# Routed experts: issuing the next expert's weight loads before the landing of the one ahead is awaited

## The diff under test

In the loop over the experts that fill the ring again, SP issues both transfers of an expert (gate and up, then down), and after that waits for the gate and up of the expert ahead of it, passes that on, waits for that expert's down, and passes that on. Before, it waited for the same expert's gate and up at the end of the turn, and for the down of the expert ahead between the two loads. The signal for the gate and up of the last expert of the first ring filling moves into the loop, and the one for the last expert behind it.

```diff
             sp.wait_ge(dn_slot[2], 16)
             sp.sem_inc(dn_ready, 1)
-            sp.wait_ge(gu_slot[RING - 1], 64)
-            sp.sem_inc(gu_ready, 1)
             with sp.Fori(1, NE // RING) as g:
                 for s in range(RING):
 
                     last_of = ...
                     sp.wait_ge(gu_mm, last_of + 1)
                     load_gate_up(g, s)
-
-                    if s == 0:
-                        sp.wait_ge(dn_slot[RING - 1], g * 16)
-                    else:
-                        sp.wait_ge(dn_slot[s - 1], g * 16 + 16)
-                    sp.sem_inc(dn_ready, 1)
                     sp.wait_ge(dn_mm, last_of + 1)
                     load_down(g, s)
 
-                    sp.wait_ge(gu_slot[s], g * 64 + 64)
+
+                    before, turn = (RING - 1, g) if s == 0 else (s - 1, g + 1)
+                    sp.wait_ge(gu_slot[before], turn * 64)
                     sp.sem_inc(gu_ready, 1)
+                    sp.wait_ge(dn_slot[before], turn * 16)
+                    sp.sem_inc(dn_ready, 1)
+            sp.wait_ge(gu_slot[RING - 1], 64 * NE // RING)
+            sp.sem_inc(gu_ready, 1)
             sp.wait_ge(dn_slot[RING - 1], 16 * NE // RING)
             sp.sem_inc(dn_ready, 1)
```

## What the kernel has to compute

```python
def swiglu(h, wg, wu, wd):
    return (jax.nn.silu(h @ wg) * (h @ wu)) @ wd

# in routed_moe: tokens are sorted by expert and padded to blocks of 128
def expert_block(args):
    xblk, e = args
    return swiglu(xblk, w_gate[e], w_up[e], w_down[e])

yb = lax.map(expert_block, (xb, block_e))
y = jnp.zeros((N + 1, D), jnp.float32).at[tok_buf].add(
    yb.reshape(P, D).astype(jnp.float32) * w_buf[:, None])
```

## The kernel as it stood

| what | value |
|---|---|
| time, median of 3 runs | 1,443.96 us (1,442.45 to 1,444.2) |
| profiled execution, its own time | 1,442.53 us |
| its span | 1,440.7 us |
| TensorE busy, whole span | 1,308.5 us (91%) |
| TensorE busy, 600 to 1,100 us, in steps of 100 us | 93.89, 95.67, 95.90, 97.43, 96.97 us: 479.84 of 500 |
| TensorE busy, 1,100 to 1,200 and 1,200 to 1,300 us | 99.75 and 98.70 us |
| DMA share, 600 to 1,100 us, in steps of 100 us | 0.95, 0.96, 0.98, 0.95, 0.97 |
| granted TensorE clock, 600 to 1,300 us | 1.00 of full speed in every step |
| start of the down products (L1831) of successive tiles in the chain of waits | 911.32, 920.98, 930.64, 940.30 us: every 9.66 us |
| gate, up and down issues, median issue to landing | 5.9, 8.9 and 11.3 us |

### One profiled run, no edit

How to read it: one execution, slowest core, us unless ns; L and a number is a source line. 1 busy time by engine, 2 the same in 40 slices (tenths; PEclk the granted TensorE clock), 3 DMA queues, 4 the chain that set the end, 5 groups by cost and what they waited for, 6 DMA issues and landing times.

```text
span 1440.7 us, 25978 instructions
## 1 busy us (share of the span) xinstructions
PE 1308.5 (91%) x5744; PEld 910.1 (63%) x5745; DVE 897.5 (62%) x1401; ACT 739.7 (51%) x1061; POOL 530.8 (37%) x360
## 2 busy tenths in 40 slices
PE   4999997899998999999999999998999999999950
PEld 2557654445446777676676667776777777777730
DVE  3576566817886646666566665576666456677616
ACT  4200006724335345666666665676666456676623
POOL 1100000013666422444454444554455445455430
PEclk9999998999999999999999999999999999999975
DMA  9944504042221647999999999999999888989966
GB/s 352 328 141 146 162 1 122 1 161 88 88 81 48 230 136 240 335 291 325 326 292 301 319 318 317 302 284 319 302 327 314 229 219 267 292 312 326 280 163 220
DMA packets 119337, 335.17 MB, mean 233 GB/s; under 512 B 26353, under 2 KB 30549, under 8 KB 118020
## 3 DMA queue, kind: packets, MB, share of 16 engines
q1 hardware_dynamic: 80360, 279.40, 54.3%
q0 software_dynamic: 38656, 55.16, 17.4%
q10 hardware_dynamic: 284, 0.16, 0.1%
HBM read 306.64 MB, written 62.32 MB: 256 GB/s over the span
## 4 chain that ended last, share of the span: by engine, by line
PE 47%; DMA 27%; DVE 11%; SPq 6%; issue 5%; ACT 3%; POOL 1%; DVEq 1%; ACTq 0%; POOLq 0%
DMA raw<-in_w_up_dram 23%; PE ps L1731 8%; PE ps L1733 8%; PE ps L1732 8%; PE ps L1590 5%; PE ps L1831 5%; SPq L593 3%; PE ps L1684 3%; PE ps L1811 3%; DMA arena<-in_w_ada_dram 3%; DVE arena L1207 1%; SPq L661 1%; PE ps L1595 1%; PE ps L1563 1%; POOL arena L766 1%
## 5 line engine op out<-in xcount | busy, mean ns | idle before, releaser
L796 POOL DMA_INDIRECT y_acc<-arena,idxs x166 | 316.3, 1905 | 353.0 <-DMA y_acc<-arena,idxs 211.3
L499 DVE TENSOR_TENSOR lo_ring<-raw,hi_gate_up (+1 forms) x128 | 287.6, 2289 | 149.4 <-ACT hi_gate_up L998 147.2
L998 ACT ACTIVATE hi_gate_up<-raw (+1 forms) x128 | 238.2, 1909 | 107.7 <-SPq L675 78.2
L1731 PE MATMUL ps<-hi_gate_up,xTh 128*128 x664 | 266.2, 401 | 8.2 <-DVE xTl L1431 5.6
L1732 PE MATMUL ps<-lo_ring,xTh 128*128 x664 | 259.2, 390 | 0.0
L1733 PE MATMUL ps<-hi_gate_up,xTl 128*128 x664 | 259.1, 390 | 0.0
L1831 PE MATMUL ps<-raw,aT 128*128 x332 | 158.8, 601 | 9.1 <-ACT aTh L1058 9.0
L1731 PEld LDWEIGHTS ps<-hi_gate_up,xTh 128*128 128x128 f32 x664 | 124.8, 188 | 38.1 <-issue 14.8
L1733 PEld LDWEIGHTS ps<-hi_gate_up,xTl 128*128 128x128 f32 x664 | 124.7, 188 | 25.1
L1732 PEld LDWEIGHTS ps<-lo_ring,xTh 128*128 128x128 f32 x664 | 124.8, 188 | 24.4
L787 POOL DMA_INDIRECT arena<-h_rows,idxg x86 | 95.3, 1108 | 111.5 <-DVE idxg L1440 82.9
(11 more groups left out here) (256 smaller groups left out, 1908.0 us busy)
## 6 DMA issues: line engine op xcount, KB each, us to landing
raw<-in_w_gate_dram SPq DMA_DIRECT2D x128, 512.0 KB, 5.9
raw<-in_w_up_dram SPq DMA_DIRECT2D x128, 512.0 KB, 8.9
raw<-in_w_down_dram SPq DMA_DIRECT2D x64, 1024.0 KB, 11.3
arena<-in_w_ada_dram SPq DMA_DIRECT2D x32, 512.0 KB, 7.2
arena<-in_x_prompt_dram SPq DMA_DIRECT2D x16, 512.0 KB, 4.7
arena<-in_w_ada_dram SPq DMA_DIRECT2D x8, 1024.0 KB, 20.4
x_rows<-arena SPq DMA_DIRECT2D x8, 512.0 KB, 2.9
h_rows<-arena SPq DMA_DIRECT2D x8, 512.0 KB, 2.6
```

Of the source, the lines that this page charges most:

```text
L499: return eng.tensor_tensor(lo_of(e, m), raw_of(e, m), hi_of(e, m).bitcast(F32), ALU.subtract)
L796: pool.indirect_dma_start(out=y_acc[h], out_offset=bass.IndirectOffsetOnAxis(ap=idxs[b][:, 0:1], axis=0), in_=yw[b][:, HALF[h]], in_offset ...
L998: act.activation(hi_of(e, m), raw_of(e, m), ACT.Copy).then_inc(round_gu, 1)
L1731: pe.matmul(out, at_h[:, k, :], w_h, start=first, stop=False)
```

## Expected

The prediction took TensorE to set the routed experts' pace, 9.66 us a tile. A late-signal loss of 15 to 18 us, less 5 us from earlier weights, gave +11 us: 1,455 us, range 1,437 to 1,472.

## On the chip

The edit cost 0.78% of the run time.

| | kernel before | changed kernel |
|---|---|---|
| median of 5 runs | 1,444.2 us (1,442.45 to 1,447.13) | 1,454.34 us (1,452.31 to 1,460.72) |
| ratio to before, 95% interval | 1 | 1.0078 (1.0054 to 1.0102) |
| profiled execution: span | 1,440.7 us | 1,453.1 us |

The changed kernel is slower by 10.1 us, the difference of the medians. The changed kernel is two lines shorter ahead of these lines: L996 after is L998 before, L1729 is L1731. L669 after is where gate and up are passed on (L675 before), L671 where down is.

What follows compares the result with a forecast made beforehand.

Steps and rivals of the forecast that it cites:

- That the signal stands behind the last down product, and hits the rounding after a single-tile expert: SP passes expert e on only after issuing e+1's loads, whose down load waits for e-3's last down product; some 45 tiles.
- That it comes 1.4 us later: ScalarE's rounding after a single-tile expert starts at about 934.4 instead of 932.99, counting some 0.65 us for issue and signal.
- That the next products start 0.8 us late for a single tile, since ScalarE works for 8.1 of 9.66 us: ScalarE has little slack per tile, so the next tile's products start about 0.8 us late after a single-tile expert.
- That about half of 36 us (45 tiles at 0.8 us) falls together with stalls that exist, and 15 to 18 us remain: Over the routed stage, half of at most 36 us coincides with existing stalls or is caught up by double tiles.
- That the deeper queue gives 5 us back: In the routed stage, queueing one more expert brings data only a little earlier, DMA engines being 95 to 98% busy.
- That earlier weights could give back 20 us at most, the idle time of TensorE between 600 and 1,100 us: In the routed stage TensorE is busy 479.84 of 500 us, so earlier weights can return at most the remaining 20.
- The way to the other side, two queued experts with a late signal that ScalarE absorbs, about 1,434 us: Queue runs dry between experts; two queued remove most landing stalls, ScalarE's slack absorbs the signal; faster by over 0.2%: 0.25.

## Review

### Why the prediction was right

The forecast was slower, 1,455 us; 1,454.34 us was measured. The main cause of the loss is the place of the signal in SP's program: a landing of gate and up is passed on only after the next expert's down load is issued, and that load waits for a down product. With that signal moved ahead of this wait, and the gate and up loads queued as deep as in the changed kernel, the kernel took 1,436.98 us: 17.4 us less than the changed kernel, and 7.4 us less than the kernel before, measured beside it. In that kernel the down load also waits for the landing of gate and up of the expert ahead. The late signal alone, put into the kernel before without a deeper queue, made the same stretch of 18 late tiles take 185.9 us instead of 176.5 and 175.4 us, and the whole 1,483.2 us.

- **That the signal stands behind the last down product, and hits the rounding after a single-tile expert:** right. SP's wait for the product ahead of a down load grew from 107.2 us in 24 times to 466.7 us in 61. Rounding, which had begun some 1.9 us behind the start of a tile's down products where nothing held it up, began 4.1 to 4.5 us behind it in 42 of 62 cases; some 45 were forecast from 83 tiles for 64 experts.
- **That it comes 1.4 us later:** short. It came about 2.3 us later, 1.9 against 4.1 to 4.5 us. The tile that the sum was taken from had begun to round later than most, 2.51 us behind the start of its down products, with 1.29 us of issue ahead of it.
- **That the next products start 0.8 us late for a single tile, since ScalarE works for 8.1 of 9.66 us:** about right in size, partly by luck. In runs of single tiles the changed kernel took some 9.82 and 11.25 us in turn, or 10.0 to 10.8 us each: on average 10.5 us, against 9.66 us, so 0.9 us a tile. But 1.4 us of delay would fit into the 1.5 us that the forecast's sum leaves ScalarE; the 0.8 us was not worked out. The delay was too short and the share of it that is lost too large (0.8 of 1.4, measured some 0.9 of 2.3), and the two errors cancel. Nor is ScalarE the engine that hands it on, as is told below. (0.8 and 0.4 us for the transposed activations and SiLU don't stand in the rows named; the trace before has 0.38 and 0.39 us for the two copies and 0.39 us.)
- **That about half of 36 us (45 tiles at 0.8 us) falls together with stalls that exist, and 15 to 18 us remain:** the size was right, 17.4 us by the kernel with the signal in time. The half was a guess, and where it falls was not told: in the first 63 tiles of the stage the kernel before waited for landings just as long, so nothing was lost against it (641.8 and 642.0 us after, 647.8 and 643.8 us before; 639.2 us with the signal in time). In the 18 behind them the weights had been in time, and there the signal cost 12 to 15 us (188.1 and 190.4 us against 176.5 and 175.4 us). Some 2 us of that in one trace and 4 us in the other is a term that the forecast didn't have: TensorE's granted clock, 1.00 in the rest of these tiles, was 0.50 for 3.4 us once in the one trace and twice in the other.
- **That the deeper queue gives 5 us back:** 7.4 us, by the same kernel. (The wait for landings is the queue's longest in total, 390.1 us; the longest single wait in those rows, 11.4 us, was for a down product.)
- **That earlier weights could give back 20 us at most, the idle time of TensorE between 600 and 1,100 us:** this step was wrong, though it changed nothing in the sum. The first 63 tiles of the kernel before took 647.8 us where 63 times 9.66 us is 608.6 us, so 39.2 us over, and 34.4 us of that lies between 600 and 1,100 us. The profile models how long a matmul takes, and the busy share hides part of such stalls; the distance between the same instruction of successive tiles shows them.
- **The way to the other side, two queued experts with a late signal that ScalarE absorbs, about 1,434 us:** it didn't come, but the queue's part of it is real. With the signal in time the kernel took 1,436.98 us.

That ScalarE doesn't work around the delay is seen in its order: in one tile late in the changed kernel, scaling of the last output could have started at 1,332.1 us, when its down product had ended, and started at 1,336.66 us, behind the rounding that waited for the signal. The Trainium skill, in "PSUM — Partial Sum Buffer", section "Engine vs sequencer instructions", says that ScalarE's queue is a strict FIFO; the trace agrees, by that 4.5 us.

How the delay then reaches TensorE can be read from the trace. VectorE writes the low parts of gate and up (4.49 us) behind the rounding, and the low part of the activations behind these. In that tile the latter was ready 1.46 us after the down products had begun, in the kernel before 0.54 us ahead of them. TensorE's own sequencer waits for it before it issues the split down products, and reads two table entries for the next tile only behind them. In the changed kernel these reads began at 1,331.74 us, as the last down product began, and TensorE stood idle for 1.21 us until the next transposes at 1,333.34 us; in the kernel before the same reads ran behind products that were still queued, and no idle time shows. Such idle time adds up to 18.9 us in 23 cases in the changed kernel (the longest 1.9 us), 8.5 us in 16 before, 8.0 us in 13 with the signal in time; in 22 of the 23 the transposes begin 0.06 us after the sequencer has ended its work on the second read. TensorE waited directly for ScalarE's activations for 1.0 us, once. The Trainium skill, in "DMA: Bandwidth & Descriptors", section "Latency and other measured facts", gives some 600 ns as the floor of a tensor_load; here the trace differs, with a median of 0.305 us for the 166 reads (0.46 and 0.33 us in that tile), and the measurement decides. No run here took these reads away, so what they alone cost stays open.

### What to carry to other kernels

Where one engine issues transfers and also passes their landings on, each signal stands behind every wait ahead of it in that engine's program. Before a queue is made deeper, list for each signal which waits it now stands behind, and ask when its consumer wants it; here the deeper queue with the signal in time was worth 7.4 us, and the place of the signal cost 17.4 us. In this kernel the place that worked was directly behind the issue that keeps the queue full and ahead of the wait for a free buffer.

### What the runs showed of the hardware that had not been expected

The start of the routed stage spread from 554.4 to 563.3 us between two traces of the same kernel, and its end by 3.9 us only (82nd tile at 1,378.71 and 1,382.56 us): the stretch that waits for weights made up 4 us, and the 18 tiles behind it 1.1 us (176.5 and 175.4 us). So a difference of the spans of two single traces says little of a change here; the stretches have to be compared one by one.

The late signal went with a loss of clock, too. In the changed kernel's two traces TensorE stood idle ahead of the transposes of one tile for 1.57 us, and of two for 1.60 and 1.48 us; 1.0 to 1.4 us after each of these the granted clock fell from 1.00 to 0.50 for 3.4 us. The same tile took 11.80 us in the trace in which the clock held and 13.72 us in the other. It isn't this change's alone: the second trace of the kernel before has one such fall, at 1,010.1 us, behind 1.92 us of idle time.
